# Key rows turned in 32x32 blocks by VectorE instead of transposed by TensorE, in one decoder layer on one core

## The edit

The `k_rows` tasks leave the list. VectorE turns each 128 x 576 block straight from the feature-major keys into a stage buffer with one transpose, which turns every 32 x 32 block by itself; the first three blocks are turned during the `dil_q` tasks, the other six ahead of the emptying of `nsa_q` 0. In the stage a token's features lie in four groups of 32 partitions, so GpSimd issues eight stores for a block (four groups, prompt and sample), in runs of 32 floats. With nine tasks fewer the bank numbers of the last tasks shift, and the wait ahead of the attention is for `cmp_v` 1 in place of `cmp_v` 0.

```diff
+STAGED = 4 * 2 * 16
@@ projection_tasks
     t += [("dil_k", c) for c in range(6)]
-    t += [("k_rows", c) for c in range(6)]
     t += [("nsa_q", c) for c in range(4)]
-    t += [("k_rows", c) for c in range(6, 8)]
     t += [("hidden", kv) for kv in range(2)]
-    t += [("k_rows", 8)]
     t += [("cmp_k_T", 0), ("cmp_v", 0), ("cmp_v", 1)]
+K_ROWS = (6, 7, 8, 0, 1, 2, 3, 4, 5)
@@
-        stage = [view(48896 + 640 * i, NT, P) for i in range(3)]
+        stage = [view(48896 + 640 * i, TOK) for i in range(3)]
@@ SyncE, and likewise GpSimd in two places
             for i in range(3):
-                sp.wait_ge(stage_out[i], 96)
+                sp.wait_ge(stage_out[i], 3 * STAGED)
@@ TensorE
-                elif kind == "k_rows":
-                    proj_emptied(pe, *(("dil_k", a) if a < 6 else ("cmp", (2, 0, 1)[a - 6])))
-                    for i in range(NT):
-                        src = kT[:, a] if a < 7 else cmp_rows[:, a - 7]
-                        m = token_rows(i)
-                        dst = bank(n, 0)[:, i * P:(i + 1) * P] if i < QT else bank(n, 1)[0:m, 0:P]
-                        mm = nc.tensor.transpose(dst, src[:, i * P:i * P + m], ident)
@@
             pe.wait_ge(act_emptied, p_act)
-            proj_emptied(pe, "cmp_v", 0)
+            proj_emptied(pe, "cmp_v", 1)
@@ VectorE
+            def turn_rows(x):
+                c = K_ROWS[x]
+                proj_emptied(dve, *(("dil_k", c) if c < 6 else ("cmp", (2, 0, 1)[c - 6])))
+                if x >= 3:
+                    dve.wait_ge(stage_out[x % 3], STAGED * (x // 3))
+                v.transpose(stage[x % 3], kT[:, c] if c < 7 else cmp_rows[:, c - 7]).then_inc(rows_turned, 1)
+
             for n, (kind, a) in enumerate(proj):
                 if p_owner[n][0]:
                     continue
+                if (kind, a) == ("nsa_q", 0):
+                    for x in range(3, 9):
+                        turn_rows(x)
+                if kind == "dil_q" and a < 6 and a % 2 == 0:
+                    turn_rows(a // 2)
                 dve.wait_ge(filled, n + 1)
@@
-                elif kind == "k_rows":
-                    if a >= 3:
-                        dve.wait_ge(stage_out[a % 3], 32 * (a // 3))
-                    v.tensor_copy(stage[a % 3][:, 0:QT, :], bank(n, 0).rearrange("p (i c) -> p i c", i=QT))
-                    last = v.tensor_copy(stage[a % 3][0:NS, QT, :], bank(n, 1)[0:NS, 0:P])
@@ GpSimd
-            for c in range(9):
-                proj_emptied(pool, "k_rows", c)
+            for x, c in enumerate(K_ROWS):
+                pool.wait_ge(rows_turned, x + 1)
                 name = "kv" if c >= 6 else f"dil{c // 2}"
                 col = (256, 0, 128)[c - 6] if c >= 6 else c % 2 * P
-                first = QT - O[name + "_prompt"].shape[2] // P
-                dst = token_view(name + "_prompt").rearrange("(i p) c -> p i c", p=P)
-                pool.dma_start(dst[:, :, col:col + P], stage[c % 3][:, first:QT, :]).then_inc(stage_out[c % 3], 16)
-                pool.dma_start(token_view(name + "_sample")[:, col:col + P], stage[c % 3][0:NS, QT, :]).then_inc(stage_out[c % 3], 16)
+                past = SEQ - O[name + "_prompt"].shape[2]
+                for q in range(4):
+                    blocks = stage[x % 3][32 * q:32 * q + 32].rearrange("i (b j) -> i b j", j=32)
+                    c0 = col + 32 * q
+                    for part, dst in ((blocks[:, past // 32:SEQ // 32], token_view(name + "_prompt")),
+                                      (blocks[:, SEQ // 32:TOK // 32], token_view(name + "_sample"))):
+                        pool.dma_start(dst[:, c0:c0 + 32].rearrange("(b i) j -> i b j", i=32), part).then_inc(stage_out[x % 3], 16)
```

More of the change, by code:

```diff
@@ L564, in bass_hybrid_decoder_step_kernel @@
         stage_out = sems("stage_out", 3)
+        rows_turned = sem("rows_turned")
         v_out = sem("v_out")
@@ L2424, in _ @@
                 store_rows(pool, f"dil{t}", 256, 256 * t, 256)
-            for c in range(9):
-                proj_emptied(pool, "k_rows", c)
+            for x, c in enumerate(K_ROWS):
+                pool.wait_ge(rows_turned, x + 1)
                 name = "kv" if c >= 6 else f"dil{c // 2}"
                 col = (256, 0, 128)[c - 6] if c >= 6 else c % 2 * P
-                first = QT - O[name + "_prompt"].shape[2] // P
-                dst = token_view(name + "_prompt").rearrange("(i p) c -> p i c", p=P)
-                pool.dma_start(dst[:, :, col:col + P], stage[c % 3][:, first:QT, :]).then_inc(stage_out[c % 3], 16)
-                pool.dma_start(token_view(name + "_sample")[:, col:col + P], stage[c % 3][0:NS, QT, :]).then_inc(stage_out[c % 3], 16)
+                past = SEQ - O[name + "_prompt"].shape[2]
[5 more added lines that the diff above has]
+                        pool.dma_start(dst[:, c0:c0 + 32].rearrange("(b i) j -> i b j", i=32), part).then_inc(stage_out[x % 3], 16)
             proj_all_emptied(pool)
             for i in range(3):
-                pool.wait_ge(stage_out[i], 96)
+                pool.wait_ge(stage_out[i], 3 * STAGED)
             nc.gpsimd.memset(q_dil, 0.0)
```

## What the kernel has to compute

```python
parts = split_projection(xp @ w_in[l])            # (1, 512, ...), the same for the sample tokens
for g, (window, dilation) in enumerate(((128, 1), (512, 4), (2048, 16))):
    hs = slice(g * 4, (g + 1) * 4)                # 4 heads of 64
    keep = min(window, S)
    states.append(jnp.stack([k[:, S - keep:, hs], v[:, S - keep:, hs]], axis=2))
ck, cv, sk, sv, wk, wv = nsa_rows(parts)          # each 2 heads of 64
kv_rows = jnp.stack([ck, cv, sk, sv], axis=2)
```

## The kernel as it stood

| | |
|---|---|
| time, median of 3 runs | 1304.41 us (1304.23 to 1305.19) |
| span of the profiled execution | 1301.3 us |
| TensorE matmul busy | 1256.9 us (97%) |
| VectorE busy | 338.5 us (26%) |
| ScalarE busy | 228.5 us (18%) |
| GpSimd busy | 103.3 us (8%) |
| software DMA queue (issued by GpSimd) | 13888 packets, 36.31 MB, 11.0% of 16 engines' span |
| chain of waits that ended last | TensorE 91%, VectorE 4%, DMA 2%, rest 4% |

### Its profile

The page is one execution under the profiler, slowest core; times in us unless marked ns, Lnnn a source line. Parts: engine busy times, 40 slices in busy tenths (PEclk is TensorE's granted clock), DMA queues, the critical chain, the costliest instruction groups (busy, mean ns, idle before and its releaser), DMA issues.

```text
span 1301.3 us, 16012 instructions
## 1 busy us (share of the span) xinstructions
PE 1256.9 (97%) x6395; PEld 776.3 (60%) x6395; DVE 338.5 (26%) x1004; ACT 228.5 (18%) x550; POOL 103.3 (8%) x170
## 2 busy tenths in 40 slices
PE   7999999999989999999999999999999999999976
PEld 5777667778766666767677777444544433333432
DVE  2130001301066774222201111354411101011116
ACT  1000100000157875233200000001001101000002
POOL 1000001002040003030000000000120101010021
PEclk9999999999999999999999999999899999999997
DMA  9973233451222005553390300630368999999924
GB/s 279 124 147 70 85 124 108 122 123 52 99 75 65 2 2 175 165 172 99 100 256 1 129 1 1 232 128 33 144 212 335 346 378 392 432 404 429 385 82 169
DMA packets 92897, 217.13 MB, mean 167 GB/s; under 512 B 19360, under 2 KB 67424, under 8 KB 86517
## 3 DMA queue, kind: packets, MB, share of 16 engines
q1 hardware_dynamic: 78934, 179.78, 39.0%
q0 software_dynamic: 13888, 36.31, 11.0%
HBM read 192.28 MB, written 22.17 MB: 165 GB/s over the span
## 4 chain that ended last, share of the span: by engine, by line
PE 91%; DVE 4%; DMA 2%; ACT 1%; issue 1%; SPq 1%; POOL 0%; DVEq 0%; ACTq 0%; POOLq 0%
PE ps L1011 32%; PE ps L1462 13%; PE ps L638 10%; PE ps L1316 7%; PE ps L1471 7%; PE ps L1065 5%; PE ps L1146 3%; PE ps L1181 3%; PE ps L1157 3%; PE ps L1102 1%; PE ps L1251 1%; DMA arena<-c_pick_dram 1%; PE ps L1440 1%; PE ps L1291 1%; PE ps L1600 1%
## 5 line engine op out<-in xcount | busy, mean ns | idle before, releaser
L1011 PE MATMUL ps<-arena 128*128 128x288 f32 x1696 | 415.6, 408 | 1.8 <-issue 0.8
L1011 PEld LDWEIGHTS ps<-arena 128*128 128x128 f32 x1696 | 322.4, 191 | 91.9 <-issue 1.3
L1462 PE MATMUL ps<-arena 128*32 128x512 f32 (+2 forms) x896 | 167.4, 594 | 0.9 <-DVE arena L2321 0.9
L638 PE MATMUL ps<-arena 128*128 128x512 f32 (+3 forms) x456 | 152.4, 545 | 1.9 <-DVE arena L2283 1.7
L1462 PEld LDWEIGHTS ps<-arena 128*32 128x32 f32 (+2 forms) x896 | 58.2, 129 | 106.7 <-issue 106.3
L638 PEld LDWEIGHTS ps<-arena 128*128 128x128 f32 (+1 forms) x456 | 67.3, 173 | 81.9 <-issue 78.4
L1316 PE MATMUL ps<-arena 128*128 128x288 f32 x384 | 99.0, 408 | 0.0
L1471 PE MATMUL ps<-arena 128*32 128x512 f32 (+2 forms) x448 | 85.1, 595 | 1.8 <-DVE arena L2324 1.8
L1316 PEld LDWEIGHTS ps<-arena 128*128 128x128 f32 x384 | 70.5, 190 | 20.0 <-issue 2.8
L1065 PE MATMUL ps<-arena 128*128 128x384 f32 (+1 forms) x192 | 63.9, 494 | 0.0
L1146 PE MATMUL ps<-arena 64*128 64x256 f32 (+4 forms) x288 | 54.9, 435 | 3.9 <-DVE arena L1989 3.7
(11 more groups left out here) (273 smaller groups left out, 853.7 us busy)
## 6 DMA issues: line engine op xcount, KB each, us to landing
arena<-expert_w_gate_dram SPq DMA_DIRECT2D x16, 2048.0 KB, 12.3
arena<-expert_w_up_dram SPq DMA_DIRECT2D x16, 2048.0 KB, 12.4
arena<-expert_w_down_dram SPq DMA_DIRECT2D x16, 2048.0 KB, 13.6
arena<-w_in_dram SPq DMA_DIRECT2D x7, 1536.0 KB, 7.6
arena<-w_in_dram SPq DMA_DIRECT2D x10, 1024.0 KB, 12.0
y_d<-arena POOLq DMA_DIRECT2D x12, 512.0 KB, 10.8
arena<-x_prompt_dram SPq DMA_DIRECT2D x8, 512.0 KB, 9.1
arena<-w_in_dram SPq DMA_DIRECT2D x2, 2048.0 KB, 36.1
```

Source lines behind the costliest of these rows:

```text
L638: return lambda k: nc.tensor.matmul(product_rows(n, i, h)[:, 0:w], lhs(k)[:, i * P:i * P + m], rhs(k, h), start=(k == 0), stop=(k == chunk ...
L1011: mm = nc.tensor.matmul(bank(n, b)[:, 0:HALF], lhs(k), rhs[:, k, b * HALF:(b + 1) * HALF], start=(k == 0), stop=(k == chunks - 1))
L1462: mm = nc.tensor.matmul(ps[rows, up_bank(p, j), :], xgT[p % 3][:, k, rows], matrix(r, j)[:, k, :], start=(k == 0), stop=(k == KC - 1))
```

## Timing with the edit

Change in run time: -0.39%.

The changed kernel takes 1298.50 us (median of 5 runs, 1297.50 to 1301.44) against 1304.23 us for the kernel before in the same comparison. The ratio over all runs is 0.9961 (that of the two medians alone would be 0.9956), with a 95% interval of 0.9949 to 0.9974: 5.1 us faster, 3.4 to 6.7 us by the interval. In a second comparison, beside the experiments, the ratio was 0.9982 (0.9968 to 0.9995), which is 2.3 us.

The account below looks back on a forecast made before the run. TensorE was taken to bound the stretch from queries and keys through the hidden product, without a gap at full granted clock. Sum: 1304.4 - 4.36 (transposes) + 0.3 (new wait) = 1300.4 us, range 1298.8 to 1302.8.

Parts of the forecast that it names:

- direction: Whole kernel: faster, chance 0.76; within 0.2%, 0.17; slower, 0.07.
- main term: TensorE, queries and keys through hidden product: two groups of key-row transposes leave the chain, 3.27 and 1.09 us, 4.36 in all.
- the price of the new wait: Attention's first scores wait for VectorE's copy of the last compressed values; one short matmul and a hand-over add 0.3 us, estimated.
- What gives nothing: Last five transposes, before the compressed values: removing their 0.71 us gains nothing, since TensorE still waits for ScalarE's gelu.
- What has room: VectorE turns and short stores: 7.76 us per key chunk; a block's stores, even at 24 us, finish well within 31 us.
- The way to a slower time: Stage buffers: stores over 55 us for three blocks stall VectorE, then TensorE, some 20 us; about 1320 us; slower, chance 0.07.
- Whether it arrives: Behind the stretch, to the kernel's end: this chain releases everything behind, so the shift should pass to the end.

## Looking back

### Why the prediction was right in its direction and its main term, with the price of the new wait too small

The main cause of the gain is TensorE's own time for the transposes, which stood in its unbroken chain. Two kernels show it that both turn the key rows on VectorE and both keep the old wait ahead of the attention: with the 45 transposes put back on TensorE, their results unread, the median was 1303.67 us, without them 1299.75 us, 3.9 us less. In their traces, the way from the dilated queries to the attention's first bias add took 119.63 and 115.37 us. Against the kernel before, the one with the transposes put back had a ratio of 0.9994 (0.9980 to 1.0009); the changed kernel had 0.9961 (0.9949 to 0.9974), and 0.9982 (0.9968 to 0.9995) when it was compared again.

**What goes.** Forecast were 4.36 us, the 3.27 and 1.09 us of the two groups between projection matmuls. The queries and keys shrank from 97.59 to 93.12 us, by 4.47 us. With the transposes put back the stretch took 97.48 us, so 4.36 us are theirs to the hundredth; the other 0.11 us were gone there too, where VectorE no longer copies from PSUM, and what they were no trace shows. The point was to price a transpose by its place in the chain and not by its record: a single one shows 273 ns in the trace of before (min, median, max of the line, in ns),

```profile
L1092 PE MATMUL ps<-arena x45: 271/273/273, 307.4 to 360.7; 128*128 128x128 f32 x36, 128*64 128x128 f32 x9
```

but thirty of them took 3.27 us there, 109 ns each, since their records overlap. Forty-five times 273 ns would have promised 12.3 us. The Trainium skill's page "TensorE: Matmul & The Clock Gate", Part 4 on PE-mode transpose, gives about 275 ns for a 128x128 one in bf16 within a kernel. The 273 ns of the fp32 records here are close to it; what the chain paid for one was 109 ns.

**What gives nothing.** The last five transposes, 0.71 us of TensorE, were forecast to be free, because ScalarE's gelu holds up the next product anyway. From the end of the hidden product to that product it is 361.68 - 360.45 = 1.23 us before and 357.91 - 356.68 = 1.23 us after.

**What comes back.** The mechanism was named, the size was too small, and one part was left out. The attention's first scores now wait for VectorE's copy of the last compressed values; forecast were 0.3 us, an estimate, and it is 0.64 us: 0.14 us of hand-over and 0.51 us of TensorE, four matmul instructions by the chain, until VectorE begins. With the old wait put back, VectorE's first bias add came 0.64 us sooner relative to the rest. The estimate had counted one short matmul and a hand-over. The part left out is the clock. With the new wait, the granted clock fell 1 to 2 us behind the first scores in all three traces, from the level of 2.4 GHz towards that of 1.2 GHz (0.62 to 0.70 in the lowest four-microsecond row of each), and the mean clock of 24 runs was 0.987, against 0.989 in 59 runs with the old wait. By the medians, the two kernels with the new wait lie 1.5 and 2.2 us above the one with the old, where the stretch accounts for 0.53. The lower clock fits as the rest, but that is not shown: the traces have no steady loss in the attention.

**What has room.** The turns and the short stores were forecast to lie beside the path, and they do: with all of them left out the stretch from the dilated queries to the first bias add took 115.91 us, to a hundredth what it takes with them. The forecast allowed 24 us for the stores of a block, four times the 6.0 us of a kv store; the last blocks are dilated keys, whose prompt stores of 256 KB had taken 2.8 us. The last block was turned from 309.00 us on, its last store was issued at 314.32 us, and such a store lands in 1.7 us: about 7 us from turn to landing, where a buffer is turned into again after 23 us. The way to a slower time, VectorE stuck at a stage buffer, never opened: VectorE's turns waited 50.3 us for ScalarE and nothing for stores.

**Whether it arrives.** The attention's first bias add comes 3.82 us earlier relative to the start of the stretch, against 4.06 us forecast; behind it no trace ties a loss to the changed work, and the clock may take some of the gain away. The total is known less well. The forecast was 1300.4 us, between 1298.8 and 1302.8; the median of 1298.50 us lies 0.3 us under that range, while the ratio on the 1304.41 us that the forecast started from gives 1299.3 us, within it. The ratios say 5.1 us in the first comparison and 2.3 us in the second (0.0018 of 1304.3), and 3.82 us lies in both intervals. The changed kernel itself took 1298.50 us in the first and 1301.99 us in the second, beside 1304.23 and 1304.27 us for the kernel before. Nothing in the traces explains that: the start of the stretch, the attention and the rest of the span vary by 2.6 to 5.6 us from trace to trace, also between two of one kernel. So how near the first time came to the forecast is in part chance, and the stretch is the firmer evidence. The Trainium skill's page "VectorE: DVE Perf Modes", section "The three transpose paths", says that VectorE turns 32x32 blocks only, so that its result is not a full transpose. Here this shows in the stores, whose runs are 32 floats long, and a block of 128 x 576 took 0.78 us beside the path.

**Left open.** What the clock costs is not settled. Within one kernel, a run whose mean clock is 0.001 lower is about 0.9 us longer, and the new wait goes with 0.0018 less; that makes some 1 to 2 us, an estimate from a correlation. From the first bias add to the first early product of the merge, though, the three traces with the new wait took 133.8 us on the mean, and so did the three with the old one. The 3.5 us between the two medians of the changed kernel stay unexplained as well.

### What to carry to other kernels

Where one engine is the chain without a gap, taking an instruction off it is worth its slot in the chain of waits in order of time; the duration in its record can be more than double that. Ask for each removed piece what the engine would wait for next: here 0.71 us of transposes gave nothing and 4.36 us gave all. Removing tasks from a rotation of buffers also renumbers those behind, and a wait that moves from one buffer to the next has a price of its own: what used to lie under it, and possibly a lower clock behind it. The kernel here that dropped the transposes and kept the old wait, at the cost of one extra transpose of 0.11 us, had the lowest median of its comparison, 1299.75 us.

### What the runs showed of the hardware

- The key rows are 2208 KB by the sizes of their stores, so 4416 runs of 512 B before and 17664 runs of 128 B after. The packets of the whole software queue rose by only 1392 (13888 to 15280), and its share of the DMA engines from 11.0% to 11.3%. GpSimd paid more: its busy time rose from 103.3 to 133.5 us, at 0.55 to 0.66 us for an issue.
- A stretch in which TensorE is never idle repeats to 0.01 us between traces (93.12 us in four of them), while the time up to that stretch differed by 1.9 us between two traces of the same kernel (246.21 and 248.15 us).
- A wait of TensorE ahead of the first scores came with a lower granted clock: it fell 1 to 2 us behind them in three traces of three, and over 24 runs the mean clock was 0.987, against 0.989 in 59 runs without that wait.
